# Eight-core hybrid DeltaNet layer: the x step of the block inverse adds its correction on VectorE instead of through an identity product

### Which function is being tuned?

```python
a_mat = jnp.where(strict, bc[..., :, None] * kk * decay, 0.0)
rhs = jnp.concatenate([vc * bc[..., None], kc * (bc * jnp.exp(gc))[..., None]], axis=-1)
sol = lax.linalg.triangular_solve(a_mat, rhs, left_side=True, lower=True, unit_diagonal=True)
```

### What does the change do?

The identity product of the x step is dropped, so PSUM holds only the correction. DVE adds it to the even columns of x_half in place, where ACT copied the sum. The two adds of a level stand on DVE behind both of its masks; the convolutions of that level come behind the adds, except those of the head's own values in head 0, which stay ahead of them. `values` and the next head's convolutions stand behind the adds too. A wait on the evacuation of PSUM banks is written out ahead of the residual products, which ACT's order gave before.

```diff
--- before.py
+++ after.py
@@ -1256,10 +1256,9 @@
                 pe.wait_ge(yev, h * N + n - 1)
                 if h * M + n - 3 > 0:
                     pe.wait_ge(xev, h * M + n - 3)
-                pe.matmul(packed(2 + q, q, 1 << lv), core.id_h[:, :], halves(x_h, q, 1 << lv, 0), start=True, stop=False)
                 for u in range(a, b):
                     mm = pe.matmul(bank[2 + q][:, (u - a) * P // 2:(u - a + 1) * P // 2], y_h[:, u, :], pm[:, q, u - a, :],
-                                   start=False, stop=(u == b - 1))
+                                   start=True, stop=True)
                 mm.then_inc(xp, 1)
 
             def y(n):
@@ -1314,6 +1313,8 @@
                 pe.wait_ge(xev, h * M + M)
                 pe.wait_ge(bld, h * 4 + ub + 1)
                 e_made(pe, h, ub - 2)
+                if h + 1 < HEADS and ub < 2:
+                    pe.wait_ge(evac, (h + 1) * 6 + 2 + ub)
                 pe.matmul(quad(4 + ub % 2, b - a), id_e[:, :], x_h[:, a:b, :], start=True, stop=False)
                 pe.matmul(quad(4 + ub % 2, b - a), core.id_h[:, :], id_ne[:, :].unsqueeze(1).broadcast_to([P, b - a, P]), start=False, stop=False)
                 for u in range(a, b):
@@ -1531,12 +1532,8 @@
                 act.activation(b_h[:, a:b, :], ut[:, a:b, :], ACT.Copy).then_inc(bhd, 1)
             if h + 1 < HEADS:
                 act_evacuate(act, h + 1, 0)
-            N, M = 2 * LEVELS, 2 * LEVELS - 2
+            N = 2 * LEVELS
             for lv in range(LEVELS):
-                if lv:
-                    for q in range(2):
-                        act.wait_ge(xp, h * M + 2 * lv + q - 1)
-                        act.activation(halves(x_h, q, 1 << lv, 0), packed(2 + q, q, 1 << lv), ACT.Copy).then_inc(xev, 1)
                 for q in range(2):
                     act.wait_ge(yp, h * N + 2 * lv + q + 1)
                     act.activation(halves(y_h, q, 1 << lv, 1), packed(q, q, 1 << lv), ACT.Copy).then_inc(yev, 1)
@@ -1713,8 +1710,16 @@
                     k = UG[q][1] - UG[q][0]
                     dve.tensor_tensor(pm[:, q, 0:k, :].rearrange("p c (b s) -> p c b s", s=1 << lv), packed(q, q, 1 << lv),
                                       level_mask(lv, q), ALU.mult).then_inc(pmd, 1)
-                if q:
-                    for op in (CONV_REST if h else CONV_FIRST).get(lv, ()):
+                if q and not h:
+                    for op in CONV_FIRST.get(lv, ()):
+                        dve_conv(dve, h, *op)
+                if q and lv:
+                    for g in range(2):
+                        dve.wait_ge(xp, h * (N - 2) + 2 * lv + g - 1)
+                        even = halves(x_h, g, 1 << lv, 0)
+                        dve.tensor_tensor(even, packed(2 + g, g, 1 << lv), even, ALU.add).then_inc(xev, 1)
+                if q and h:
+                    for op in CONV_REST.get(lv, ()):
                         dve_conv(dve, h, *op)
                 if q and lv == 3:
                     values(0)
```

### What did one profiled run look like?

How to read it: one execution, slowest core, us unless ns; L and a number is a source line. 1 busy time by engine, 2 the same in 40 slices (tenths; PEclk the granted TensorE clock), 3 DMA queues, 4 the chain that set the end, 5 groups by cost and what they waited for, 6 DMA issues and landing times. The chain is left out here.

```text
span 1278.2 us, 23809 instructions; the slowest of 8 cores (1262.5 to 1278.2 us)
## 1 busy us (share of the span) xinstructions
PE 1123.5 (88%) x9725; PEld 969.7 (76%) x9725; DVE 712.6 (56%) x1532; ACT 463.1 (36%) x1013; POOL 135.0 (11%) x141
## 2 busy tenths in 40 slices
PE   5868899997968798898898898898998987598999
PEld 3436697886767597797797797796896976498998
DVE  0770193442257758657658667677676574226750
ACT  4260213332224435435435445445445454201000
POOL 0350010001112102102102102102020010000000
PEclk9658999999978999989989989999999979598999
DMA  9966943444000000000000000000000000199954
GB/s 288 300 193 193 290 162 99 148 143 143 11 23 1 18 1 17 19 1 18 18 17 1 18 18 1 18 18 18 1 18 2 1 1 2 53 320 326 335 196 154
DMA packets 48792, 115.24 MB, mean 90 GB/s; under 512 B 2925, under 2 KB 29933, under 8 KB 47662
## 3 DMA queue, kind: packets, MB, share of 16 engines
q1 hardware_dynamic: 48686, 113.72, 27.9%
HBM read 113.19 MB, written 0.52 MB: 89 GB/s over the span
## 5 line engine op out<-in xcount | busy, mean ns | idle before, releaser
L1134 PE MATMUL dn_bank<-h_hi,dn_w_lo 128*128 128x440 f32 (+1 forms) x384 | 150.6, 392 | 0.0
L1134 PE MATMUL dn_bank<-h_hi,dn_w_hi 128*128 128x440 f32 (+1 forms) x384 | 148.8, 388 | 0.0
L1134 PE MATMUL dn_bank<-h_lo,dn_w_hi 128*128 128x440 f32 (+1 forms) x384 | 144.5, 376 | 0.0
L1714 DVE TENSOR_TENSOR p_masked<-dn_bank,constants 128x512 f16<-128x512 f32 x96 | 58.6, 653 | 64.3 <-PE dn_bank L1249 64.3
L227 PE MATMUL ps_late<-h,late_w 128*128 128x130 f32 x704 | 81.8, 280 | 4.0 <-DVE h L2074 4.0
L227 PE MATMUL ps_own<-h_attention,own_w 128*128 128x130 f32 (+1 forms) x640 | 80.4, 282 | 5.3 <-DMA own_w<-in_w_aq 3.4
L227 PEld LDWEIGHTS ps_late<-h,late_w 128*128 128x128 f32 x704 | 81.7, 196 | 4.2 <-issue 4.2
L1539 ACT ACTIVATE x_half<-dn_bank 128x512 f16<-128x512 f32 x96 | 50.0, 568 | 91.8 <-PE dn_bank L1261 91.5
L227 PEld LDWEIGHTS ps_own<-h_attention,own_w 128*128 128x128 f32 x640 | 76.6, 195 | 6.9 <-issue 6.1
L1624 DVE SCALAR_TENSOR_TENSOR v_conv<-conv_in,vectors,v_conv 128x436 f32<-128x436 f32 (+2 forms) x96 | 78.4, 817 | 1.7
L1134 PEld LDWEIGHTS dn_bank<-h_hi,dn_w_lo 128*128 128x128 f32 x384 | 74.7, 195 | 3.3
(11 more groups left out here) (340 smaller groups left out, 2482.6 us busy)
## 6 DMA issues: line engine op xcount, KB each, us to landing
late_w<-in_w_up SPq DMA_DIRECT2D x44, 512.0 KB, 11.5
mix_w_ada<-in_w_ada SPq DMA_DIRECT2D x16, 1024.0 KB, 12.1
down_w<-in_w_down SPq DMA_DIRECT2D x8, 1408.0 KB, 9.7
ffn_w_ada<-in_w_ada SPq DMA_DIRECT2D x8, 1024.0 KB, 8.2
dn_w_raw<-in_w_dn SPq DMA_DIRECT2D x16, 512.0 KB, 3.6
x_line<-in_xT SPq DMA_DIRECT2D x8, 853.0 KB, 17.5
own_w<-in_w_aq SPq DMA_DIRECT2D x8, 512.0 KB, 6.7
own_w<-in_w_dq SPq DMA_DIRECT2D x8, 512.0 KB, 9.7
```

The costliest lines, as they stand in the source:

```text
L1134: mm = pe.matmul(out, (w_lo if v == 2 else w_hi)[tile][:, k, :], (core.h_lo if v == 1 else core.h_hi)[:, k, t0:t0 + n], start=(k == 0 and ...
L1714: dve.tensor_tensor(pm[:, q, 0:k, :].rearrange("p c (b s) -> p c b s", s=1 << lv), packed(q, q, 1 << lv), level_mask(lv, q), ALU.mult).the ...
```

### How fast was the old version?

| | before |
|---|---|
| median of 3 runs | 1288.12 us (1286.76 to 1288.67) |
| profiled execution, slowest core | 1278.2 us span (cores 1262.5 to 1278.2) |
| PE busy | 1123.5 us, 88% |
| DVE busy | 712.6 us, 56% |
| ACT busy | 463.1 us, 36% |
| identity products of the x step (L1259) | 96, 37.6 us busy, 392 ns mean |
| copies of x by ACT (L1539) | 96, 50.0 us busy, 568 ns mean |
| masks by DVE (L1714) | 96, 58.6 us busy, 653 ns mean |

### What did the forecast say?

TensorE was taken as nearly always occupied in the levels, each head's end moving with its queue's waits on DVE's masks, x and y. Middle heads +11 us, head 0 +3, last head -1: +13 us, 1301 us, range 1283 to 1312 us.

### Did it help?

Run time went up by 3.2%.

The change makes the kernel slower: 1329.07 us median (1327.29 to 1329.65) against 1288.12 us, ratio 1.0318 with a 95% interval of 1.0297 to 1.0338. The profiled execution's spans are 1314.6 to 1327.1 us by core.

What follows compares the result with a forecast made beforehand.

Steps and rivals of the forecast that it cites:

- DVE's queue in front of the masks: Levels of each head: values and convolutions stand behind two x adds of about 1.22 us, so later masks come late.
- the price of the hand-back on DVE: x step of each level: two DVE adds of about 1.22 us replace ACT's two copies of 1.03 us, about even.
- late masks of 2.8 us in each of six heads: Six middle heads: 2.8 us lost a head, 1.0 given back by TensorE's shorter steps, +1.8 us each, 11 us.
- 3 us in head 0: Head 0: its own convolutions also stand ahead of the adds, put at +3 us.
- the two convolutions of level 5: Level 5: convolutions priced at 1.38 us, after values of 1.01 us, both behind 1.2 us of adds.
- the masks of level 3: Five convolutions of 3.2 us behind the level 2 adds end at 701.4; masks started at 699.99 before: 1.4 us late.
- those of level 6: Masks of level 6: about 1.1 us late behind level 5's adds, values and convolutions, with no filler to cover it.
- level 4: Level 4 of a middle head: a loss put at 0.3 us.
- the correction of level 2: Level 2 of a middle head: correction done at about 697.0, adds to 698.2.
- 1.0 us a head: Six levels of a middle head: TensorE's shorter steps give back an estimated 1.0 us, not the full 2.4 us.
- the rest end in waits: Most of TensorE's steps end in waits on DVE's late masks, so the 2.4 us a head is not kept in full.
- -1 us: The last head, which has no filler: put at -1 us.

### Why was the prediction wrong?

The forecast was slower, by 13 us to 1301 us with 1312 us as the upper end; it became slower by about 41 us, to 1329.07 us. The direction held, and so did the reason given for it, DVE's queue in front of the masks. The step that failed is the price of the hand-back on DVE: late masks of 2.8 us in each of six heads and 3 us in head 0, some 20 us, where the hand-back moved to DVE by itself measured about 51 us. The forecast had no term for a collision with GpSimd, none for TensorE's clock, and too small a one for head 0.

**The main cause.** Handing x back on DVE puts two operations (1.22 us together) into DVE's in-order queue, ahead of the convolutions, and these ahead of the next level's masks, for which TensorE waits: its x step stood idle 57.1 us, of which 54.7 us for masks, against 21.7 us before. With the identity product kept and only the hand-back moved from ACT to DVE, the seven heads from 0 to 6 took 685.7 us against 635.1 us before and 680.2 us after the change, so the move to DVE is the whole loss and dropping the product beside it pays 5.5 us back. DVE's copy and its add take the same time there, 0.65 us each.

**A collision that was not foreseen, about 16 us.** The prediction priced the two convolutions of level 5 at the 1.38 us that they took before. In heads 0 to 5 they took about 4 us (4.03 us in one head followed): the later start put them beside GpSimd's split of the next weights. In the kernel before the split ran beside and behind the last masks, and there it stretched a convolution of level 6, which took 2.52 us beside it and 0.44 us after the change. Delaying the split until the residual masks brought the two convolutions back to 1.38 us and took 15.6 us off the seven heads (680.2 to 664.6 us). The Trainium skill, "SBUF — State Buffer", section "Who interferes with whom", states that a VectorE instruction with two SBUF inputs contends with a GpSimd instruction that reads SBUF, and that the order of issue decides which of the two blocks. The trace agrees: the convolutions have both inputs in SBUF, and 1.38 us became 4.03 us beside the split and was 1.38 us without it.

**Convolutions behind the adds, about 17 us; foreseen, and near the right size.** The prediction put the masks of level 3 at 1.4 us late, those of level 6 at 1.1 us and level 4 at 0.3 us, in each of six heads. Without the collision, the step from level 5 to 6 took 4.54 us against 3.63 us before, 0.9 us late; from level 2 to 3 it took 7.51 us against 6.61 us, also 0.9 us; from level 4 to 5 it took 4.59 us against 4.50 us. With the convolutions inside the levels cut to 8 columns in heads 1 to 6 (most of the keys then keep stale values), these steps fell to 3.66, 5.88 and 4.27 us and the seven heads by another 17.2 us, to 647.4 us; that is 2.9 us for each of the six heads, next to the 2.8 us forecast. The forecast let the correction of level 2 end about 0.25 us earlier than the profile before gives (from 696.86 us, 0.39 us long); that is too little to matter here.

**TensorE's clock was taken as given.** The prediction counted 1.0 us a head as saved by the missing identity products, 6 us in six heads. Beside the hand-back on DVE the seven heads gained 5.5 us from it. That the size is near is partly luck: the prediction let the rest end in waits, where the runs show a slower clock. With the product left out of the kernel before and ACT still copying (x then lacks its old value), the seven heads went from 635.1 to 637.0 us and the time by a ratio of 0.9973 (0.9909 to 1.0038). The four steps from level 2 to 6 became 0.2 to 0.8 us shorter there, but from level 1 to 2 the granted clock was 0.74 and in level 6 0.64, where it was 1.00 in the kernel before, and these steps grew by 0.8 and 0.6 us. After the change they grew by 0.9 us each, and no term of the forecast stands for this. From level 1 to 2 the missing product lowers the clock: with it back and DVE still handing x back, the step was at its old 4.16 us and the clock at 1.00 in most heads. In level 6 it is not the product alone: there the clock stayed at 0.53 with the product back, in a head where TensorE had to wait for DVE's masks.

**The first and the last head.** Head 0 was put at +3 us; from its first masks (level 0) to its residual masks it took 48.0 us against 40.8 us on the same core, +7.2 us, and still 45.1 us with the later split. Its own convolutions stand ahead of the adds, so their length goes into the hand-back of x: its step from level 1 to 2 took 7.92 us against 5.53 us. The last head, put at -1 us, took 31.7 us against 29.5 us (medians of eight cores). About half of this comes with the missing product: with it left out and ACT still copying, the last head took 30.7 us.

**The sum.** The seven heads grew by 45.1 us. It can be taken apart in another order too. Leaving out the product, with ACT still copying, makes 1.9 us of it. From there to the hand-back on DVE with the split delayed and the convolutions narrow it is 10.4 us (637.0 to 647.4 us), of which head 0 has 6.7 us (98.0 to 104.7 us, medians of the cores). The whole convolutions add 17.2 us, and the split at its old place 15.6 us. What the fallen clock costs beside the waits was not tried by itself, and the cores of the kernel before differ by 15 us in this stretch, so the small terms are not certain.

### What carries over to other kernels?

Work that is moved to an engine with 56% busy time is not free if that engine runs short gating operations in order: look at what stands between two gating operations, stage by stage, and count the idle time there, not the share of the span. When an operation slips by a microsecond, look at what the other engines do at its new place, here GpSimd on the shared SBUF. And before a product is dropped to save TensorE time, look at whether TensorE is the bound in that stage and what its granted clock does without it: here, with nothing else changed, the time saved in four steps of a head came back as a slower clock in two others (637.0 us for seven heads against 635.1 us).

### What did the runs show of the hardware that was not expected?

- Leaving out 96 half-precision products of 448 or 512 columns, with nothing else changed, lowered the granted clock from 1.00 to 0.74 from level 1 to 2 and to 0.64 in level 6, in one head followed. TensorE's wait for the masks of level 1 was no longer than before (1.66 us against 1.65 us). With the products back and DVE handing x back it was 1.00 from level 1 to 2 in most heads, but 0.53 in level 6. The Trainium skill, "TensorE: Matmul & The Clock Gate", Part 1, names two states, 1.2 and 2.4 GHz, chosen by how busy TensorE has been. The trace agrees with both levels: 0.50 throughout level 6 after the change, 1.00 before.
- A pair of VectorE operations with both inputs in SBUF grew from 1.38 to 4.03 us beside GpSimd's split. The two GpSimd operations stretched little in return: the subtraction took 2.59 us there and 2.35 us with the split delayed.
